# Latent and grouped-query attention with a turned sum over the values, and four changed orders in the later mixers

## The edit

In latent and grouped-query attention the values become the stationary side and the transposed probabilities stream, so that the sum comes out with head dimensions on partitions and queries along the columns, two heads in the upper and two in the lower 64 partitions of the bank. VectorE takes the reciprocals of the row sums; TensorE multiplies them, spread over 64 columns, with the identity, which gives each query's reciprocal on 64 partitions; ScalarE copies that to a tile (`over`), and VectorE multiplies it into the sum. The transposes of the attention outputs (8 in latent, 16 in grouped-query attention) are left out, and the high and low parts are made from the outputs in SBUF. In the later layers four orders change: the second copy of the compressed probabilities ahead of a split (ScalarE), the last drains of the mixers' input projection ahead of one, and, in sparse attention, the shares against splits and, for steps from 8, gate sums against splits (VectorE).

```diff
 PLAN1.batches("mqk", "AAADAAAD")
-PLAN1.batches("mla", "AD" * 4)
-PLAN1.batches("ocat", "B")
+PLAN1.batches("mla", "ADA" * 4)
 PLAN1.product("wout", 3)
...
 PLAN1.batches("gqk", "AA")
-PLAN1.batches("gqa", "ADADADAAAAAAAAAD")
-PLAN1.batches("go", "B")
+PLAN1.batches("gqa", "ADA" * 3 + "AAA" * 4 + "ADA")
 PLAN1.product("gwo", 4)
...
                         v=lambda h, kt, q=q: mkv[:, kt, 4 * q + h, 64:128], nk=S, p=P0[i % 2], pt=PT0[i % 2],
-                        scale=DK1 ** -0.5, bias=None, out=cat_a[:, m, 256 * q:256 * q + 256].rearrange("p (h d) -> p h d", h=4)))
+                        scale=DK1 ** -0.5, bias=None, place=[(h % 2, h // 2) for h in range(4)], over=over_mla,
+                        out=cat_a[:, 2 * q:2 * q + 2, m * P:m * P + P]))
             return out
...
                         i = len(out)
-                        o = go[:, m, 512 * pair:512 * pair + 512].rearrange("p (h b d) -> p b h d", h=4, b=2)[:, :, 2 * x_:2 * x_ + 2, :]
+                        c = 4 * pair + 2 * x_
                         at_ = [(slice(64 * b, 64 * b + 64), 2 * x_ + h) for b in range(2) for h in range(2)]
...
                             v=lambda s, kt, pair=pair: gqkv[:, kt, 1280 + 64 * (2 * pair + s // 2):1344 + 64 * (2 * pair + s // 2)],
-                            nk=S, p=P1[i % 2], pt=PT1[i % 2], scale=0.125, bias=None, out=o))
+                            nk=S, p=P1[i % 2], pt=PT1[i % 2], scale=0.125, bias=None, place=[divmod(s, 2) for s in range(4)],
+                            over=over_gqa, out=go[:, c:c + 2, m * P:m * P + P]))
             return out
...
-            def attention(B, stage, groups, ag0, extra=None, needs={}, turned=None, summed=None):
+            def attention(B, stage, groups, ag0, extra=None, needs={}, turned=None, summed=None, across=None):
...
                     first_tb.append(t)
-                    t += g["nk"] // P
+                    t += g["nk"] // P + (across is not None)
                 n = len(groups)
...
                             pe.wait_ge(o_ready, a)
-                        for h in range(4):
+                        if across is not None:
+                            across_sum(g).then_inc(o_done, 1)
+                        for h in range(4) if across is None else ():
                             o = pb[1][:, h * 64:h * 64 + 64]
...
                                 last = pe.matmul(o, g["pt"][:, h, kt, :], g["v"](h, kt), start=kt == 0, stop=kt == nt - 1)
-                        last.then_inc(o_done, 1)
+                        if across is None:
+                            last.then_inc(o_done, 1)
+                    if across is not None and 1 <= i <= n:
+                        pe.wait_ge(share_ready, across + i)
+                        denominators(B, first_tb[i - 1] + 2, groups[i - 1], share[:, (i - 1) % 2, :])
+            def across_sum(g):
+                for kt in range(2):
+                    for j in range(2):
+                        for e in range(2):
+                            h = g["place"].index((e, j))
+                            last = pe.matmul(pb[1][64 * e:64 * e + 64, j * P:j * P + P], g["v"](h, kt), g["pt"][:, h, kt, :],
+                                             start=kt == 0 and j == 0, stop=kt == 1, tile_position=(0, 64 * e), skip_group_check=True)
+                return last
+            def denominators(B, tb, g, part):
+                bank_used(B, tb)
+                for j in range(2):
+                    for e in range(2):
+                        h = g["place"].index((e, j))
+                        last = pe.matmul(pb[B.bank(tb)][64 * e:64 * e + 64, j * P:j * P + P], part[:, h:h + 1].broadcast_to([P, 64]), ident,
+                                         start=j == 0, stop=True, tile_position=(0, 64 * e), skip_group_check=True)
+                last.then_inc(tb_done, 1)
...
                     late_batch("cat2", [cat_b[:, m, k * P:k * P + P] for k in range(2) for m in range(M)])
-                if i == 5:
-                    pe.wait_ge(o_ready, AG_MLA + 2)
-                    late_batch("cat0", [cat_a[:, m, k * P:k * P + P] for k in range(2) for m in range(M)])
-            attention(B, "mla", mla_groups(), AG_MLA, between_heads, {0: lambda: copied(B, tb_mqk + 4), 2: lambda: copied(B, tb_mqk + 8)})
-            tb = B.plan.tb["ocat"]
-            def last_heads():
-                pe.wait_ge(o_ready, AG_GQA)
-                square(B, tb, lambda m, k: cat_a[:, m, 256 + k * P:256 + k * P + P], 2, 4)
+            attention(B, "mla", mla_groups(), AG_MLA, between_heads, {0: lambda: copied(B, tb_mqk + 4), 2: lambda: copied(B, tb_mqk + 8)}, across=0)
+            def heads_split(t):
+                pe.wait_ge(cat_hi, t)
+                pe.wait_ge(cat_lo, t)
             late_copied("cat2")
-            product_tile(B, "wout", 0, (oTh, oTl), last_heads)
-            product_end(B, "wout", 3, (oTh, oTl), lambda t: late_copied("cat0") if t == 1 else copied(B, tb + 1), "n1", 1)
+            product_tile(B, "wout", 0, (oTh, oTl))
+            product_end(B, "wout", 3, (oTh, oTl), heads_split, "n1", 1)
             ffn(B, "f0", 0, "n1", 1, (B, "n2", 2))
...
             tb_gqk = B.plan.tb["gqk"]
-            tb_go = B.plan.tb["go"]
...
-            def out_blocks(b):
-                pe.wait_ge(o_ready, AG_GQA + 2 * b + 2)
-                return [go[:, m, 256 * b + k * P:256 * b + k * P + P] for k in range(2) for m in range(M)]
             def out_copied(t):
-                if t == 3:
-                    copied(B, tb_go + 1)
-                else:
-                    late_copied(f"outs{t}")
+                pe.wait_ge(out_hi, t + 1)
+                pe.wait_ge(out_lo, t + 1)
...
-            def attention(B, stage, groups, ag0, extra=None, after=None, between=None, copy_leads=(), shared=None):
+            def attention(B, stage, groups, ag0, extra=None, after=None, between=None, copy_leads=(), shared=None, across=False):
                 first_tb, t = [], B.plan.tb[stage]
...
                     first_tb.append(t)
-                    t += g["nk"] // P
+                    t += g["nk"] // P + across
                 n = len(groups)
-                for i in range(n + 1):
+                for i in range(n + 1 + across):
+                    if across and i >= 2:
+                        tb = first_tb[i - 2] + 2
+                        act.wait_ge(tb_done, B.tb0 + tb + 1)
+                        if i >= 4:
+                            act.wait_ge(o_ready, ag0 + i - 3)
+                        act.activation(groups[i - 2]["over"][:, i % 2, :], pb[B.bank(tb)][:, 0:S], ACT.Copy).then_inc(tb_act, 1)
                     if extra:
...
-            attention(B, "mla", mla_groups(), AG_MLA, late_heads_T, None, lambda i: cat_high("cat0", 2) if i == 4 else None, (3,))
+            def heads_high(q):
+                act.wait_ge(o_ready, AG_MLA + 2 * q + 2)
+                act.activation(oTh[:, 2 * q + 2:2 * q + 4, :], cat_a[:, 2 * q:2 * q + 2, :], ACT.Copy).then_inc(cat_hi, 1)
+            attention(B, "mla", mla_groups(), AG_MLA, late_heads_T, None, lambda i: heads_high(0) if i == 4 else None, (3,), across=True)
             ahead(B, "wout", 0)
-            hi_T(B, B.plan.tb["ocat"], oTh[:, 4:6, :])
+            heads_high(1)
             side_split(B, "f0")
...
                     act.activation(gqT[:, 4:6, :], bank2(0), ACT.Copy).then_inc(late_act, 1)
-                if i in outs_turned:
-                    outs_high(outs_turned[i])
+                if i in outs_split:
+                    outs_high(outs_split[i])
                 if i == 8:
...
-                act.wait_ge(late_done, late_no(f"outs{b}") + 1)
-                act.activation(yh[:, 2 * b:2 * b + 2, :], bank2(0), ACT.Copy).then_inc(late_act, 1)
-            attention(B, "gqa", gqa, AG_GQA, None, lambda i: queries(5) if i == 1 else None, between, (4, 5, 6, 7))
-            outs_high(2)
+                act.wait_ge(o_ready, AG_GQA + 2 * b + 2)
+                act.activation(yh[:, 2 * b:2 * b + 2, :], go[:, 2 * b:2 * b + 2, :], ACT.Copy).then_inc(out_hi, 1)
+            attention(B, "gqa", gqa, AG_GQA, None, lambda i: queries(5) if i == 1 else None, between, (4, 5, 6, 7), across=True)
             side_split(B, "f1")
+            outs_high(3)
             ahead(B, "gwo", 1)
-            hi_T(B, B.plan.tb["go"], yh[:, 6:8, :])
             ahead(B, "gwo", 2)
...
                 compressed_T(0)
+                compressed_T(1)
                 ahead(B, "gates", 1)
-                compressed_T(1)
                 square_T(B, plan.tb["ya"], 2, aTh)
...
-            def attention(B, stage, groups, ag0, drain, extra=None, before=None, between=None, ends=None, shares=None):
+            def attention(B, stage, groups, ag0, drain, extra=None, before=None, between=None, ends=None, across=False):
                 first_tb, t = [], B.plan.tb[stage]
...
                     first_tb.append(t)
-                    t += g["nk"] // P
```

(73 more changed lines are left out.)

## The computation

```python
def blocked_attention(q, k, v, scale):      # q (B, H, S, Dk); H = G * R query heads per kv head
    ...
        sc = jnp.einsum('bgrqd,bgkd->bgrqk', qblk, k, preferred_element_type=jnp.float32) * scale
        p = jax.nn.softmax(sc, axis=-1)
        return jnp.einsum('bgrqk,bgkd->bgrqd', p.astype(v.dtype), v)
    ...

def mla_mixer(...):           # layer 0: 8 heads, S = 256, Dk = 96, Dv = 64
    ...
    o = blocked_attention(qh, kh, v, (MLA_NOPE + MLA_ROPE) ** -0.5)
    return o.transpose(0, 2, 1, 3).reshape(b, s, MLA_HEADS * MLA_V)

def gqa_axial_mixer(...):     # layer 1: 16 query heads, 4 kv heads, Dk = Dv = 64
    ...
    o = blocked_attention(axial(q), axial(k), v, GQA_HEAD_DIM ** -0.5)
    return o.transpose(0, 2, 1, 3).reshape(b, s, GQA_HEADS * GQA_HEAD_DIM) @ w_o

def first_block(x, ...):
    for layer in range(DEPTH):                          # DEPTH = 2
        if layer % 2 == 0:
            ...
            x = x + jnp.concatenate([o_a, o_b], axis=-1) @ w_out_ab[i]   # o_a latent, o_b dilated
        else:
            x = x + gqa_axial_mixer(...)
        x = x + swiglu(rmsnorm(x, ffn_norm[layer]), ffn_w_in[layer], ffn_w_out[layer])
    return rmsnorm(x, final_norm)

def second_block(x, ...):
    for l in range(DEPTH):
        x = x + FFN_RES_WEIGHT * swiglu_ffn(rms_norm(x, ffn1_norm[l]), ffn1_w1[l], ffn1_w2[l])
        h = rms_norm(x, mix_norm[l])
        ...   # proj = h @ w_in; y_a gated MLP, y_b retention, y_c sparse attention with compressed keys
        mix = g_a * (y_a @ w_branch_out[l, 0]) + g_b * (y_b @ w_branch_out[l, 1]) + g_c * (y_c @ w_branch_out[l, 2])
        x = x + mix @ w_o[l]
        ...
```

## Where the time went without the edit

| what | value |
|---|---|
| median of 3 runs | 1889.96 us (1888.83 to 1890.34) |
| the profiled execution's own time | 1889.18 us |
| its span | 1887.4 us |
| TensorE matmul busy | 1863.6 us (99%) |
| TensorE weight load busy | 1601.0 us (85%) |
| VectorE busy | 1340.6 us (71%) |
| ScalarE busy | 861.5 us (46%) |
| granted TensorE clock | 0.999 of full |

### Its profile

How to read it: one execution, slowest core, us unless ns; L and a number is a source line. 1 busy time by engine, 2 the same in 40 slices (tenths; PEclk the granted TensorE clock), 3 DMA queues, 4 the chain that set the end, 5 groups by cost and what they waited for, 6 DMA issues and landing times.

```text
span 1887.4 us, 28201 instructions
## 1 busy us (share of the span) xinstructions
PE 1863.6 (99%) x10664; PEld 1601.0 (85%) x10664; DVE 1340.6 (71%) x1697; ACT 861.5 (46%) x1107; POOL 124.5 (7%) x155
## 2 busy tenths in 40 slices
PE   9999999999999999999999999999999999999998
PEld 8998888888888888888877888888888897788887
DVE  5677777776767777776776677677767776677777
ACT  5564434564334543444375533344335337644333
POOL 1001200330000100000300100010000020010000
PEclk9999999999999999999999999999999999999999
DMA  8424555425555565545434465566554444355553
GB/s 306 179 90 147 200 183 194 168 82 207 197 199 187 232 219 185 200 147 188 164 133 163 176 225 180 198 229 224 192 187 180 164 149 168 138 197 209 181 196 116
DMA packets 48548, 343.46 MB, mean 182 GB/s; under 512 B 5472, under 2 KB 5504, under 8 KB 8784
## 3 DMA queue, kind: packets, MB, share of 16 engines
q1 hardware_dynamic: 43200, 310.92, 45.8%
q0 software_dynamic: 5264, 31.35, 4.5%
HBM read 341.20 MB, written 1.05 MB: 181 GB/s over the span
## 4 chain that ended last, share of the span: by engine, by line
PE 63%; DVE 1%; ACT 1%; issue 1%; POOL 0%; DVEq 0%; ACTq 0%; POOLq 0%
PE bank L1068 16%; PE bank L856 12%; PE bank L858 11%; PE bank L857 11%; PE bank L1067 7%; PE bank L919 1%; PE bank L1070 1%; DVE wlo L2065 1%; PE bank L1147 1%; ACT whi L1586 1%; PE bank L964 1%; PE bank L959 1%; PE bank L960 1%; PE bank L1519 0%; ACT p L1730 0%
## 5 line engine op out<-in xcount | busy, mean ns | idle before, releaser
L2065 DVE TENSOR_TENSOR wlo<-raw,whi 128x2048 fp32r<-128x2048 f32 x292 | 673.0, 2308 | 238.1 <-ACT whi L1586 237.5
L1586 ACT ACTIVATE whi<-raw 128x2048 fp32r<-128x2048 f32 x293 | 559.1, 1909 | 252.9 <-PE bank L858 247.0
L1068 PE MATMUL bank<-ysp,whi 128*128 128x512 f32 x1920 | 666.2, 396 | 0.0
L1067 PE MATMUL bank<-ysp,wlo 128*128 128x256 f32 x1680 | 468.9, 279 | 0.0
L1068 PEld LDWEIGHTS bank<-ysp,whi 128*128 128x128 f32 x1920 | 347.9, 188 | 66.9
L1067 PEld LDWEIGHTS bank<-ysp,wlo 128*128 128x128 f32 x1680 | 316.8, 189 | 10.7
L1669 ACT ACTIVATE sg<-sg 128x256 f32<-128x256 f32 x120 | 50.1, 418 | 468.3 <-DVE sg L2262 468.3
L856 PE MATMUL bank<-whi,ysp 128*128 128x512 f32 (+3 forms) x592 | 217.0, 367 | 4.6 <-DVE gates L2745 2.8
L858 PE MATMUL bank<-whi,ysp 128*128 128x512 f32 (+3 forms) x592 | 212.8, 359 | 0.0
L857 PE MATMUL bank<-wlo,ysp 128*128 128x512 f32 (+3 forms) x592 | 212.5, 359 | 0.0
L856 PE MATMUL bank<-whi,hl 128*128 128x512 f32 x528 | 206.1, 390 | 0.0
(11 more groups left out here) (359 smaller groups left out, 2356.2 us busy)
## 6 DMA issues: line engine op xcount, KB each, us to landing
raw<-stream SPq DMA_DIRECT2D x294, 1024.0 KB, 4.8
sr<-side POOLq DMA_DIRECT2D x10, 1024.0 KB, 5.4
gbc<-gains POOLq DMA_DIRECT2D x11, 512.0 KB, 3.9
cw<-small POOLq DMA_DIRECT2D x2, 2048.0 KB, 10.7
gbias<-gate_rows POOLq DMA_DIRECT2D x6, 512.0 KB, 4.0
dbias<-dilb POOLq DMA_DIRECT2D x1, 2304.0 KB, 12.9
lng<-rows POOLq DMA_DIRECT2D x2, 1024.0 KB, 5.3
tab<-second POOLq DMA_DIRECT2D x1, 1724.0 KB, 14.0
```

Source lines behind the costliest of these rows:

```text
L1067: pe.matmul(o[:, 0, :], lo[:, k, cols], yh[:, k, :], start=False, stop=False, skip_group_check=True)
L1068: last = pe.matmul(o, hi[:, k, cols], ysp[:, :, k, :], start=k == 0, stop=k == 7)
L1586: act.activation(whi[s], raw[s], ACT.Copy).then_inc(hi_made, 1)
L2065: dve.tensor_tensor(wlo[s], raw[s], whi[s].bitcast(F32), ALU.subtract).then_inc(lo_made, 1)
```

## On the chip

Change in run time: +0.16%.

| what | before | after |
|---|---|---|
| median | 1890.23 us (1888.69 to 1892.24, 20 runs) | 1893.24 us (1891.61 to 1894.8, 20 runs) |
| the profiled execution's own time | 1889.18 us | 1893.85 us |
| its span | 1887.4 us | 1892.1 us |
| TensorE matmul busy | 1863.6 us | 1864.4 us |
| granted TensorE clock | 0.999 | 0.997 |

The ratio after to before is 1.0016, with a 95% interval of 1.0009 to 1.0023: 3 us slower.

A forecast was written before the change was run, and what follows sets the result against it. TensorE was taken to bound the kernel: 5 us from value sums, 3 from transposes and 2 from orders made 10 us less, with 4 taken off for waits: 1884 us, range 1880 to 1888.5.

The forecast's parts named there:

- 4 us for both: Taken off the gain: waits as TensorE's step nears ScalarE's load, and the third output tile's late split ending grouped-query attention.
- Cheaper value sums, 5 us: Latent and grouped-query attention: value sum 1.0 us instead of 1.9, denominators add 0.5; net 0.4 for each of 12 groups.
- transposes left out, 3 us: Attention outputs: 24 transposes go, 3.8 us of records, about 3 us in the span because records overlap.
- my fear: Attention: TensorE's step shrinks towards ScalarE's load, 2.7 us of exponentials a group plus one more copy, so some gain returns as waits.
- 2 us, and nothing for the other three: Later mixers: copy after the second compressed transpose moved ahead of a weight split, 2 us over both layers; other orders nothing.
- The way to slower that I named: Attention: halves do not overlap, value sums stay 1.9 us, denominators add 0.9 a group: about 1900 us; slower by over 0.2%, 0.08.

## Review

### Why the prediction was wrong

I forecast 1884 us, 6 less than before; the kernel took 1893.24, 3 more, outside the range of 1880 to 1888.5. The main cause is that the denominators wait for a bank: TensorE stood idle 10.3 us in five waits for ScalarE to empty it, and lost some 4 us more to the lower clock after them. With ScalarE's copy moved ahead of the exponentials in all steps and nothing else changed, the waits were 0.4 us and the kernel took 1881.04 us. Of these 12.2 us about 4 are the clock's and 8 the waits': 9.9 us of the denominators' waits went, and 2.2 came back ahead of other transposes. With the change's attention and the old orders in the later layers the kernel took 1900.38 us, so the miss would have been 16 us had those orders given nothing.

**Waits given back, "4 us for both".** This step failed. I took 4 us off the gain, for transposes waiting on a loaded ScalarE and for a late split at the end of grouped-query attention. Load was not it: with the copy moved, ScalarE has the same work and the kernel is 12.2 us faster. I also had that load too high: I added overlapping records to 2.7 us for a group's four exponentials, but they took 1.8 (from 399.50 to the copy at 401.31). For the late split TensorE shows no wait in that stretch. What I did not follow is the rotation of the banks, the buffers that TensorE writes into. Transposed batches take two banks in turn, each group had two batches, and the change makes it three. So the denominators need the bank that the group's first transposes still hold. In the five steps where ScalarE copies that bank only after the next group's exponentials, the copy ended 0.1 us before the denominators began. This could be read in the diff (a third batch, `bank_used`) and in ScalarE's order before. The Trainium skill says in "TensorEngine Tiling (Array Packing)", section "PSUM Bottleneck", that tiling speeds up TensorE but not the emptying of PSUM, which may become the bottleneck. The trace agrees in part: the value sums of grouped-query attention fell from 15.2 to 9.6 us while TensorE waited 10.3 us for copies out of PSUM, but each of those copies took only 0.6 us, and it was their place in ScalarE's order that cost, not their speed.

**The clock, which I left out.** Behind two of the five waits, and behind a wait of 1.62 us for the last group's exponentials, the granted clock fell to 0.53, 0.53 and 0.64 of full for 3.4 to 4.2 us each, that is to the lower level of 1.2 GHz for most of it. With those gaps filled by idle matmuls and the waits as long as before, it stayed at 1.00 and the kernel took 1889.08 us, 4.2 us less. Half-filled matmuls did not lower it, since with the denominators' waits repaired they ran at 1.00. The Trainium skill's page "TensorE: Matmul & The Clock Gate", Part 1, says that an idle TensorE falls to half its clock; the trace agrees, though not after every wait: behind 1.65 and 2.18 us in latent attention the mean clock stayed at 1.00, and in the repaired kernel it did so behind the same wait of 1.62 us.

**Cheaper value sums, 5 us, and transposes left out, 3 us.** The mechanism held and the size was too large. Sixteen records of the value sum take 0.92 us from start to next start and the eight of the denominators 0.54, where I had 1.0 and 0.5. But I compared such spacings with a busy time of 1.9 us, and the old sum's spacing was 1.73 to 1.83; the net for each group is 0.3 us, not 0.4. Even that hardly reaches the end. With the waits repaired TensorE is busy 56.87 us in grouped-query attention instead of 59.82, but the stretch only shrank from 61.98 to 61.67 us. The rest became idle time: waits for exponentials on that group's transposes rose from 0.8 to 2.4 us, unnamed ones from 0.2 to 1.4. That part of my fear was right, that a shorter step of TensorE would meet ScalarE. By the same reading, though no run tried it, the longest unnamed wait, 1.05 us, is the third batch again: it ends 0.1 us after ScalarE's copy of the denominators (400.35, 0.40 long), which had stood behind a weight split of 1.92 us. The repaired change is 0.8 us better than the four orders alone (1881.04 against 1881.8), less than the intervals of the two can tell from nothing.

**The four orders, "2 us, and nothing for the other three".** I counted 2 us for the copy moved ahead of a weight split in the later layers, and nothing for the other three moves there. This was mis-sized, and by luck in the other direction than the waits. Alone the four took the kernel to 1881.8 us, 8.8 less. The wait that I had read, for the second compressed transpose, was 3.1 us over the span and fell to 0.5. I passed over two other waits of the same trace, 2.8 us for gate sums and 1.3 unnamed, which went to nothing.

**The way to slower that I named,** matmuls in two halves not overlapping, did not happen: sixteen records took 0.92 us, not 1.9. I named about 1900 us for it, and the new attention with the old orders did take 1900.38, but by the waits and the clock; that the two numbers meet is chance.

### What to carry to other kernels

Before a step gets one more user of a rotating buffer, list for each use which earlier use must be emptied, by which engine, and what stands ahead of that in the engine's own order: here one copy behind the exponentials, in five steps, cost 12 us, and moving it gave them back. In a profile, an idle time marked "issue" ahead of one instruction can be a wait that the profile does not name; look for another engine's instruction that ends just before (0.1 us in all five cases here), and move it to see whether the wait goes. A saving of TensorE time is worth what the chain beside it allows: here 2.95 us of work saved in grouped-query attention shortened that stretch by 0.3.

### What the runs showed of the hardware

- Two neighbouring matmuls in the two column halves overlap: 16 records of 128 columns in 0.92 us, 57 ns each, beside 30 ns in four column places and 115 ns at full width (26 records of the idle matmuls in 2.99 us). The full-width value sum before, with 64 columns to stream, took 108 to 114 ns a record.
- A float32 matmul leaves two records in these traces and a transpose one: 13 matmuls with the identity show as 26, the eight transposes of a group's probabilities as eight.
- The clock fell behind some waits of 1.6 to 2.7 us and not behind others: in the changed kernel 2.67 and 2.26 us were followed by 0.53, and 1.65, 2.18 and 1.58 us were not. The length of the wait alone does not decide: with only the later layers' orders put back, 1.65 us in the same place was followed by 0.65, and 2.25 us was not. What decides was not settled.
